# Starting two output products ahead: the recurrent stage joined with its output stage, and the even output stage begun inside the stage before it

### What does this kernel compute?

```python
def hyena_mixer(u, short_w, short_b, filt, bias):
    uc = depthwise_conv(u, short_w, short_b, 1, 1)
    v, x1, x2 = jnp.split(uc, 3, axis=-1)
    h, z = hyena_filters(L, *filt), v
    for n, gate in enumerate((x1, x2)):
        z = gate * (centred_long_conv(z, h[n]) + bias[n] * z)
    return z

# even layer, latents (the context the same way)
y_lat = jnp.concatenate([hy_l, att_l], axis=-1) @ w_out        # 1024 -> 1024

# odd layer
a, b = rglru_gates(x_l, w_a[0], b_a[0], w_x[0], b_x[0], lam[0])
hl_f = linear_scan(a, b, hc_f[:, -1])                          # hc_f: the same scan over the context
hl_b = ...                                                     # the same, backwards
y_lat = (jax.nn.gelu(g_l) * (hl_f + hl_b)) @ w_out             # 1280 -> 1024

x_lat = x_lat + m_lat[2] * y_lat
x_lat = x_lat + m_lat[5] * swiglu(modulate(rmsnorm(x_lat, norm2_g[i]), m_lat[3], m_lat[4]), ffn_w_in[i], ffn_w_out[i])
```

### What was edited?

In the recurrent stage: `rg_out` is no stage any more, its work is part of the block of `rg_lru`. After the last gate products TensorE goes through two of the three passes (high and low weights by the high half of `y`) for the first nine blocks of `y` and for the first two output tiles. GpSimd makes the high halves of these nine blocks and both halves of the second tile's weights (and those of one half of the first tile's). VectorE makes two of the low halves before its last scan and the other eight behind it; then TensorE does the pass with them and the tenth block. The old `x` is fetched in three parts.

In the even layer: ScalarE copies the four attention tiles into their high halves within the second round of `hyena`, two tiles of `z` and the high weights at its end; TensorE goes through two passes of six tiles for the first two output tiles there, and `even_out` begins with what is left of these two.

New buffers and functions, and the programs of `hyena`:

```diff
+        home = {"hi": (8, 9, 0, 1, 4, 5, 6, 7), "lo": (2, 3, 10, 11, 12, 13, 14, 15)}
+        self.ev_hi, self.ev_lo = ([self.at(f"ev_{part}{kk}", H0 + n * T, [P, T], F32R) for kk, n in enumerate(home[part])]
+                                  for part in ("hi", "lo"))
...
+EV_ORDER = [4, 5, 6, 7, 0, 1, 2, 3]
+def out_pass(k, e, s, kk, w, x, first=False, last=False):
+    for c, m in CHUNKS[T]:
+        mm = e.matmul(k.acc[s][:, c:c + m], w[s][:, kk * P:(kk + 1) * P], x[kk][:, c:c + m], start=first, stop=last)
+    return mm
+def out_ahead(k, e, yr_read, sums):
+    ph = PH["ev_out"]
+    for s in range(2):
+        e.wait_ge(k.split_hi[s], ph.w0 + 1)
+        e.wait_ge(k.acc_free[s], ph.a0 + 1)
+        e.wait_ge(yr_read, 2 * sums)
+        for n, kk in enumerate(EV_ORDER[0:6]):
+            e.wait_ge(k.ev_z_hi, n + 1)
+            out_pass(k, e, s, kk, k.w_hi, k.ev_hi, first=(n == 0))
+    for s in range(2):
+        e.wait_ge(k.split_lo[s], ph.w0 + 1)
+        for kk in EV_ORDER[0:6]:
+            out_pass(k, e, s, kk, k.w_lo, k.ev_hi)
...
+    late_tmp = k.at("h_late_tmp", zt_at[0] + 4 * P, [P, 2 * P])
+    attT = k.at("attT", ATT0, [P, 4, T])
...
         @block.sync
...
+            out_ahead(k, e, yr_read, SUMS)
         @block.scalar
...
+                    if order and not h:
+                        e.wait_ge(sp_read, spectrum(1, "lat", 1, NL - 1) + 1)
+                        for kk in EV_ORDER[0:4]:
+                            e.activation(k.ev_hi[kk][:, :], attT[:, kk - CT, :], ACT.Copy).then_inc(k.ev_z_hi, 1)
...
+            for kk in EV_ORDER[4:6]:
+                e.activation(k.ev_hi[kk][:, :], z[:, kk, :], ACT.Copy).then_inc(k.ev_z_hi, 1)
+            for s in range(2):
+                split_hi(k, e, s, PH["ev_out"].w0, k.acc_full[s], PH["ev_out"].a0 + 1)
         @block.vector
...
-            def back_lat(yr, cv, i_tmp):
+            def back_lat(yr, cv, i_tmp, spare):
...
-                    back_lat(yr[h], cv[h], i_tmp[h])
+                    back_lat(yr[h], cv[h], i_tmp[h], late_spare if order and h else spare)
...
+                if order:
+                    for s in range(2):
+                        split_lo(k, e, s, PH["ev_out"].w0)
...
-                    back_ctx(yr_c[h], cv_c[h], i_tmp[h])
+                    back_ctx(yr_c[h], cv_c[h], late_tmp if order else i_tmp[0])
...
         @block.gpsimd
...
```

The programs of `even_out`:

```diff
         @block.sync
...
-            e.dma_start(k.x[:, :, :], d["x"]).then_inc(x_in, 16)
+            e.dma_start(k.x[:, 0:2, :], d["x"][:, 0:2, :]).then_inc(x_in, 16)
+            e.wait_ge(x_in, 16)
+            e.dma_start(k.x[:, 2:, :], d["x"][:, 2:, :]).then_inc(x_in, 16)
...
-            e.wait_ge(x_in, 16)
+            e.wait_ge(x_in, 32)
         @block.tensor
...
-            with e.Fori(0, ph.pairs) as i:
+            def high(s, kk):
+                e.wait_ge(k.ev_z_hi, EV_ORDER.index(kk) + 1)
+                out_pass(k, e, s, kk, k.w_hi, k.ev_hi)
+                out_pass(k, e, s, kk, k.w_lo, k.ev_hi)
+            def low(s, kk):
+                n = EV_ORDER.index(kk)
+                e.wait_ge(k.ev_z_lo, n + 1)
+                mm = out_pass(k, e, s, kk, k.w_hi, k.ev_lo, last=(n == KT - 1))
+                if n == KT - 1:
+                    mm.then_inc(k.acc_full[s], 1)
+            low(0, 4)
+            high(0, 2)
+            low(0, 5)
+            high(0, 3)
+            low(0, 6)
+            low(1, 4)
+            low(0, 7)
+            low(1, 5)
+            low(0, 0)
+            low(1, 6)
+            low(0, 1)
+            low(1, 7)
+            low(0, 2)
+            high(1, 2)
+            low(0, 3)
+            low(1, 0)
+            low(1, 1)
+            high(1, 3)
+            low(1, 2)
+            low(1, 3)
+            with e.Fori(0, ph.pairs - 1) as i:
...
-                    item(k, e, s, i + w0, i + a0, k.rhs_h, T, ready=z_ready, base=0)
+                    item(k, e, s, i + (w0 + 1), i + (a0 + 1), lambda kk: (k.ev_hi[kk], k.ev_lo[kk]), T)
...
         @block.scalar
...
-            split_hi(k, e, 0, w0, k.acc_full[0], a0 + 1)
-            for kk in range(KT):
-                e.activation(k.h_hi[:, kk, :], source(kk), ACT.Copy).then_inc(z_hi, 1)
-            with e.Fori(0, ph.pairs) as i:
+            for kk in EV_ORDER[6:8]:
+                e.activation(k.ev_hi[kk][:, :], source(kk), ACT.Copy).then_inc(k.ev_z_hi, 1)
+            for i in range(ph.pairs):
...
-                    split_hi(k, e, 1 - s, i + (w0 + s), k.acc_full[1 - s], i + (a0 + 1 + s))
+                    if i + s < ph.pairs:
+                        split_hi(k, e, s, i + (w0 + 1), k.acc_full[s], full(i + a0))
...
         @block.vector
...
-            split_lo(k, e, 0, w0)
-            for kk in range(KT):
-                e.wait_ge(z_hi, kk + 1)
-                e.tensor_tensor(k.h_lo[:, kk, :], source(kk), k.h_hi[:, kk, :].bitcast(F32), ALU.subtract
-                                ).then_inc(z_ready, 1)
-            e.wait_ge(x_in, 16)
-            with e.Fori(0, ph.pairs) as i:
+            for n, kk in enumerate(EV_ORDER):
+                e.wait_ge(k.ev_z_hi, n + 1)
+                e.tensor_tensor(k.ev_lo[kk][:, :], source(kk), k.ev_hi[kk][:, :].bitcast(F32), ALU.subtract
+                                ).then_inc(k.ev_z_lo, 1)
+            for i in range(ph.pairs):
...
-                    split_lo(k, e, 1 - s, i + (w0 + s))
+                    if i + s < ph.pairs:
+                        split_lo(k, e, s, i + (w0 + 1))
+                    e.wait_ge(x_in, 32 if i else 16)
...
```

The programs of `rg_lru`; all of `rg_out` (shown above) is taken out:

```diff
+    ph_out = PH["rg_out"]
+    w1, a1, base, half = ph_out.w0, ph_out.a0, k.sqs, RT // 2
+    x_in, cleared, y_hi_done, y_lo_done = k.sem("ro_x_in"), k.sem("ro_cleared"), k.sem("ro_y_hi"), k.sem("ro_y_ready")
+    y_hi = k.at("y_hi", H0, [P, RT, LAT], F32R)
+    y_lo = k.at("y_lo", H0 + RT * LAT, [P, RT, LAT], F32R)
+    x_first = k.at("x_first", R0 + 8 * T, [P, 1, LAT])
+    x_rest = k.at("x_rest", R0, [P, KT - 1, LAT])
...
+    wb_hi = k.at("wb_hi", SS0, [P, 2, half * P], F32R)
+    wb_lo = k.at("wb_lo", R0 + 9 * T, [P, 2, half * P], F32R)
...
+    EARLY_LOW = 2
+    old = lambda t: x_first[:, 0, :] if t == 0 else x_rest[:, t - 1, :]
...
         @block.sync
...
+            load_next(k, e, w1)
+            e.wait_ge(gated, RT)
+            e.dma_start(x_first[:, :, :], d["x_kept"][:, 0:1, :]).then_inc(x_in, 16)
+            load_next(k, e, w1 + 1)
+            e.wait_ge(x_in, 16)
+            e.wait_ge(y_done, RT + 1)
+            e.dma_start(x_rest[:, 0:1, :], d["x_kept"][:, 1:2, :]).then_inc(x_in, 16)
+            e.wait_ge(x_in, 32)
+            e.dma_start(x_rest[:, 1:, :], d["x_kept"][:, 2:, :]).then_inc(x_in, 16)
+            with e.Fori(0, ph_out.pairs - 2) as i:
+                load_next(k, e, i + (w1 + 2))
+            e.wait_ge(x_in, 48)
+        @block.gpsimd
+        def _(e):
+            def halve(h, pair, hi, lo):
+                e.wait_ge(k.w_full[h], pair * 16 + 16)
+                e.tensor_copy(hi, k.w[h][:, 0:half * P]).then_inc(k.split_hi[h], 1)
+                e.wait_ge(k.split_hi[h], pair + 1)
+                e.tensor_tensor(lo, k.w[h][:, 0:half * P], hi.bitcast(F32), ALU.subtract).then_inc(k.split_lo[h], 1)
+            e.wait_ge(k.acc_full[1], full((RT - 1) * 3 + a0))
+            halve(1, w1, k.w_hi[1][:, 0:half * P], k.w_lo[1][:, 0:half * P])
+            for b in range(RT - 1):
+                e.wait_ge(y_done, b + 2)
+                e.tensor_copy(y_hi[:, b, :], y[:, b, :]).then_inc(y_hi_done, 1)
+            e.wait_ge(k.acc_free[1], a1 + 1)
+            for h in range(2):
+                halve(h, w1 + 1, wb_hi[:, h, :], wb_lo[:, h, :])
+            e.wait_ge(k.acc_full[1], full(a1))
+            sum_squares(k, e, cleared, base, sq, LAT)
         @block.tensor
...
+            weights = (((k.w_hi[0], k.w_lo[0]), (k.w_hi[1], k.w_lo[1])),
+                       ((wb_hi[:, 0, :], wb_lo[:, 0, :]), (wb_hi[:, 1, :], wb_lo[:, 1, :])))
+            def one(t, b, part, x, first=False, last=False):
+                w, at = weights[t][b // half][part], b % half * P
+                for c, n in CHUNKS[LAT]:
+                    mm = e.matmul(k.acc[t][:, c:c + n], w[:, at:at + P], x[:, b, c:c + n], start=first, stop=last)
+                return mm
+            def high(t, b):
+                e.wait_ge(y_hi_done, b + 1)
+                one(t, b, 0, y_hi, first=(b == 0))
+                one(t, b, 1, y_hi)
+            def low(t, b):
+                e.wait_ge(y_lo_done, b + 1)
+                return one(t, b, 0, y_lo, last=(b == RT - 1))
+            for t in range(2):
+                e.wait_ge(k.acc_free[t], a1 + 1)
+                for b in range(RT - 1):
+                    if b % half == 0:
+                        e.wait_ge(k.split_lo[b // half], w1 + t + 1)
+                    high(t, b)
+            for t in range(2):
+                for b in range(half):
+                    mm = low(t, b)
+                if t == 0:
```

(70 more changed lines are left out.)

### What does the profiler show before the change?

One profiled execution on the slowest core, in us unless ns is written; L12 is line 12 of the kernel. 1 busy time (PEld: TensorE's weight loads), 2 busy tenths in 40 slices (PEclk: granted clock), 3 DMA queues, 4 the chain that ended last, 5 costly groups with the idle time before them and its releaser, 6 DMA issues. The chain is left out here.

```text
span 3309.9 us, 38012 instructions
## 1 busy us (share of the span) xinstructions
PE 3130.7 (95%) x14662; PEld 2499.7 (76%) x14662; DVE 1817.4 (55%) x2635; ACT 923.8 (28%) x1059; POOL 431.6 (13%) x411
## 2 busy tenths in 40 slices
PE   7999997999777999999999999999969999999999
PEld 6788854555666888888888887777758888888887
DVE  5767465675885444444444456677773433323333
ACT  4211144444112221111111111577762311111111
POOL 1100013776221100000000012000001000000000
PEclk7999997999888999999999999999989999999999
DMA  5454300003112112222222221211122111111112
GB/s 197 158 183 148 131 1 1 1 1 124 73 45 108 42 55 76 76 76 75 76 76 76 82 89 48 86 38 38 41 76 76 51 45 45 52 50 51 44 51 76
DMA packets 72186, 234.74 MB, mean 71 GB/s; under 512 B 9784, under 2 KB 19384, under 8 KB 70553
## 3 DMA queue, kind: packets, MB, share of 16 engines
q1 hardware_dynamic: 47352, 168.85, 14.7%
q0 software_dynamic: 14240, 50.94, 4.7%
q10 hardware_dynamic: 10496, 13.63, 1.2%
HBM read 207.70 MB, written 25.69 MB: 71 GB/s over the span
## 5 line engine op out<-in xcount | busy, mean ns | idle before, releaser
L255 PE MATMUL bank<-h_pair,w_hi 128*128 128x512 f32 (+1 forms) x2448 | 619.7, 379 | 24.5 <-DVE h_pair L2036 23.6
L255 PEld LDWEIGHTS bank<-h_pair,w_hi 128*128 128x128 f32 x2448 | 442.0, 188 | 113.6 <-issue 25.3
L241 DVE TENSOR_TENSOR w_lo<-w_raw,w_hi 128x1024 fp32r<-128x1024 f32 x194 | 263.9, 1360 | 339.8 <-ACT w_hi L235 337.0
L271 PE MATMUL bank<-h_pair,w_hi 128*128 128x512 f32 x1344 | 366.8, 394 | 0.0
L235 ACT ACTIVATE w_hi<-w_raw 128x1024 fp32r<-128x1024 f32 x194 | 203.8, 1051 | 568.8 <-PE bank L271 218.5
L255 PE MATMUL bank<-h_pair,w_lo 128*128 128x512 f32 (+1 forms) x1224 | 353.5, 379 | 0.0
L1967 DVE SCALAR_TENSOR_TENSOR x<-bank,c_mods,x 128x1024 f32<-128x1024 f32 (+3 forms) x280 | 273.8, 1006 | 144.5 <-PE bank L255 141.3
L271 PEld LDWEIGHTS bank<-h_pair,w_hi 128*128 128x128 f32 x1344 | 227.9, 188 | 43.4
L255 PEld LDWEIGHTS bank<-h_pair,w_lo 128*128 128x128 f32 x1224 | 221.2, 188 | 44.1
L271 PE MATMUL bank<-h_pair,w_lo 128*128 128x512 f32 x672 | 208.3, 391 | 0.0
L271 PE MATMUL bank<-hid_pair,w_hi 128*128 128x512 f32 x704 | 192.9, 395 | 0.0
(11 more groups left out here) (399 smaller groups left out, 5158.0 us busy)
## 6 DMA issues: line engine op xcount, KB each, us to landing
w_raw<-in_weights SPq DMA_DIRECT2D x194, 512.0 KB, 3.3
ada_rows<-in_ada_rows POOLq DMA_DIRECT2D x86, 256.0 KB, 3.7
ada_early<-in_ada_early SPq DMA_DIRECT2D x48, 256.0 KB, 3.1
c_rows<-in_ada_rows POOLq DMA_DIRECT2D x42, 256.0 KB, 3.8
x<-in_x SPq DMA_DIRECT2D x2, 5120.0 KB, 15.2
ada_w<-in_ada_w SPq DMA_DIRECT2D x16, 512.0 KB, 17.0
u_scratch<-uc POOLq DMA_DIRECT2D x12, 640.0 KB, 3.5
spec_lat<-f_spec ACTq DMA_DIRECT2D x4, 1792.0 KB, 7.2
```

The costliest lines, as they stand in the source:

```text
L241: e.tensor_tensor(k.w_lo[s][:, :], k.w[s][:, :], k.w_hi[s][:, :].bitcast(F32), ALU.subtract).then_inc(k.split_lo[s], 1)
L255: mm = e.matmul(out[:, c:c + m], w[:, c1:c1 + P], x[:, c:c + m], start=(first and kk == 0 and n == 0), stop=(last and kk == kt - 1 and n = ...
L271: mm = e.matmul(out[:, c:c + m], w, x[:, half, c:c + m], start=(first and n == 0), stop=(last and n == 2))
```

### What were the times without the change?

| quantity | value |
|---|---|
| median of 3 runs | 3312.75 us (3311.7 to 3313.2) |
| time of the profiled execution | 3311.67 us |
| its span in the trace | 3309.9 us |
| mean granted TensorE clock | 0.971 |
| PE busy | 3130.7 us (95%) |
| DVE busy | 1817.4 us (55%) |
| ACT busy | 923.8 us (28%) |
| POOL busy | 431.6 us (13%) |

### What did the forecast say?

The prediction took TensorE to bound the kernel, with two idle holes to fill: 20 us at the recurrent end plus 13 us at the even end make 33 us, so 3312.75 becomes about 3280 us, range 3268 to 3296.

### What happened to the run time?

| kernel | median (us) | span of the profiled execution (us) |
|---|---|---|
| before | 3312.75 | 3309.9 |
| changed | 3297.02 | 3293.9 |

What follows compares the result with a forecast made beforehand.

Steps and rivals of the forecast that it cites:

- The idle stretches, and that products would fill them: TensorE's holes of 27.04 us at the recurrent end and 23.61 us before the even output stage would take moved products.
- 14 us: Even end: gain from TensorE doing about 15 us of its 30 us for the first two tiles before 1017.
- The later transfer of x: Even output stage: x fetched later would take 1 us off the 14 us gain, leaving 13 us.
- GpSimd beside VectorE: Last scan block: two or three VectorE operations meeting GpSimd ones, 2.65 us instead of about 1.2 each, allowed 4 us.
- The tail behind the scan: Recurrent end: eight low halves, 9.2 us, then some 3.5 us of passes for tenth block and second tile, ending near 2471.5.
- The 1 us for the later tiles of the recurrent layer: Recurrent output: the next tiles' weights, ready early, would add 1 us of gain to 19 us, making 20 us.
- The low clock of the products ahead: Recurrent end, within the slower case: products ahead run at a low clock and end later than the scan; no separate size.
- 19 us: Recurrent end: gain from the second output tile being read near 2471.5 instead of at 2490.63.
- The strongest way to the other side: GpSimd stretching VectorE, slow products ahead and late x transfers leave no gain, ending near 3322; chance of slower 0.02.
- Its two prices: In the slower case: about 18 us of doubled VectorE operations in the last block, and 17 us more even-stage stall.

### Why the prediction had the direction, and twice the size

**Main cause.** The kernel is 15.7 us faster because products that waited for the last scan, or for the last part of the convolution, now run in stretches in which TensorE stood idle for 27.0 and 23.6 us. From the start of the last recurrent block's convolution to the last addition of the recurrent layer (the recurrent stretch) 13.6 us were gained, and from the first copy of context sums in the convolution's second round to the last addition of the even output stage (the even stretch) 5.0. Of what those moves could bring, 8.5 us were lost to weights that stood in line behind x in the even output stage, and 6.15 us to GpSimd's nine copies of y, beside which VectorE's operations took longer. With the weights issued ahead of x and the copies left out (which leaves the recurrent layer without a right output) the time was 15.4 us lower in the same rounds, 0.9909 of the kernel before instead of 0.9952.

**The idle stretches, and that products would fill them: right.** The prediction put 14 us on the first two even tiles. In the even part TensorE did 17.2 us of products between 999 and 1017.4 us. The first two tiles were complete at 1033.8 us, 39.8 us after ScalarE's first copy of context sums; before, the second tile was added 54.5 us after it. That is 14.7 us. ScalarE's copies of the two tiles of z without a wait did come at 995.5 us, well before the last gating of the context at 1014.7 us. By the code, the low half is taken later against the finished z and so makes up for context columns whose high half is old, except for its product with the low weights, which no pass has.

**The later transfer of x, put at 1 us: wrong, and this step cost the most.** It was not x that TensorE missed but the weights that queued behind it, which the prediction of the even part had nowhere. The change puts the first x transfer, a wait for it, and 3.75 MB more of x ahead of the next pair of weights. The weights took 12.5 to 13.2 us from issue to landing and ScalarE waited for them until 1036.50. TensorE stood for 6.74 us, and then its matmuls ran at about half speed for 5 us, at the lower of its clocks. With the weights issued ahead of x they landed in 3.2 to 4.1 us, the pause was 0.63 us and the even stretch 8.5 us shorter, 125.21 us. That is 13.5 us under the 138.75 of before, where 13 were forecast: so the step cost 8.5 us, not 1. With x in one transfer, still ahead of the weights, the stretch was only 2.3 us shorter than in the changed kernel, so 2.3 us are the dividing of x and 6.2 the place in the line. The trace of before held the hint: there, too, weights issued behind 5 MB of x took 14.8 us to land, but TensorE ended its second tile only 54.5 us after the first copy of context sums, 14.7 us later than in the changed kernel, and waited for no transfer. The Trainium skill (DMA: Bandwidth & Descriptors, section "Two DMAs through the same engine are not ordered") says that within one queue of one DMA engine descriptors start in order and are pipelined; the traces agree, by a median of 12.9 us behind x against 3.7 us ahead of it.

**GpSimd beside VectorE, put at 4 us: right in kind, too small.** The prediction allowed for two or three meetings of operations. GpSimd was in fact busy for 21.18 us with nine copies, then for 8.5 us with weights, so nearly every VectorE operation of the last block met one: the three pairs of multiplications took 4.18, 4.56 and 4.74 us instead of 2.89 each, and the scan of 1280, beside the last operation for the weights, took 4.10 instead of 2.80. The end of y came 7.65 us later relative to the last convolution. With the copies alone left out it came 1.5 us later, so 6.15 us of it go with the copies, a part of that because they push the operations for the weights back to the last scan. The rival, that the two low halves put ahead of the scan or TensorE's products stretch VectorE, falls for these 6.15 us: both stayed, and with the copies left out two of the pairs took 2.88 and 2.97 us beside a busy TensorE. Of the remaining 1.5 us the low halves may have a part; that wasn't told apart. The Trainium skill (SBUF — State Buffer, section "Who interferes with whom") says that a VectorE instruction with two SBUF inputs contends with a GpSimd instruction that reads SBUF. The traces agree: beside GpSimd's copies the scan of 1024 took 3.06 us, with GpSimd idle 2.32.

**The tail behind the scan (eight low halves and the last passes), put at 12.7 us: nearly right.** The eight low halves took 9.17 us as forecast (9.2). From the end of y to the addition of the second tile it was 14.6 us, since the second tile's own passes came behind the first's and took 3.3 us more after those. This is 1.9 us more than forecast.

**The 1 us for the later tiles of the recurrent layer: not there.** From the addition of the second tile to that of the eighth it was 82.07 us before and 82.15 us after. There was nothing to gain: TensorE was already busy for 81.90 of the 82 us from 2491 to 2573 in the kernel before.

**The low clock of the products ahead: true, and without a cost there.** The prediction feared it in its way to a slower kernel. From 2427 to 2435 us TensorE waited between products for the copies and was busy for 5.2 of the 8 us, and from 2435 to 2445 us the granted clock was 0.66. But the last product ahead ended at 2458.3 us, before the end of y at 2459.4.

**The sum.** 19 us less 3.65 (scan) less 1.9 (tail) is the 13.5 us of the recurrent part. 14 us less the measured 8.5 is 5.5, close to the 5.0 measured of the even part. A further 2.6 us lie outside both stretches. Of these, 1.5 us between the two stretches appear in all traces with the late weights and in none without; 1.0 to 1.3 of them arise right behind the even output stage, where small products of TensorE run at the lower clock for longer (granted clock 0.81 against 0.91 over 18 us), and why is open. The rest, 1.15 us, is of the size by which executions differ. Of the 17 us between forecast and result, and beyond what the forecast allowed for, the weights behind x are 7.5, the end of y 3.65, the tail 1.9, the later tiles 1 and what lies outside the stretches 2.6. The strongest way to the other side, nothing gained and 3322 us, named GpSimd's stretching and a stall of the even stage by late transfers; both came, with 7.65 us instead of 18 and 8.5 instead of 17. Its two prices would only have cancelled the 33 us and led to some 3315; the 7 us more had no price.

### What carries over to other kernels?

When products are moved ahead into an idle stretch, everything that they were hiding must move ahead as well: list each transfer that the later tiles need and put those needed first at the front of the queue, ahead of a large one that nobody needs yet. A helper engine that works beside the engine on the critical chain isn't free: nine copies by GpSimd cost VectorE's chain 6.15 us here. Price its whole busy time against that chain, not a few meetings, and count what its later operations will then run beside.

### What did the runs show of the hardware that was not expected?

- The price falls on both sides. With the nine copies left out, GpSimd's copy of 128x640 took 0.72 us where it started with VectorE's operation (a pair that then took 4.83 us, against 2.89), and 1.69 to 1.98 us elsewhere; in the changed kernel the nine copies of 128x1024 took 2.35 us each. VectorE's multiplication of 1024 went from 1.23 to 1.83 us beside them, while ScalarE's operations kept their lengths (1.35 us for the exponentials in both kernels).
- A scan of 1280 that starts while GpSimd is at work grows by nearly what that operation has left. In the changed kernel the last one starts at 2450.57 us beside an operation that ends at 2452.00, 1.43 us later, and takes 1.30 us more than the 2.80 of a scan alone; with the copies left out the scan at 2426.77 us starts 1.43 us before the end of one and takes 1.31 us more.
- A pause of 6.74 us cost 2.5 us more: the first five groups of three matmuls took 1.14 to 1.41 us each where later ones took 0.75, and the granted clock of 1034 to 1045 us was 0.73; with a pause of 0.63 us the clock stayed at 1.00 in the same stretch.
